# A chunked delta-rule inverse: its transposed form by transposes and copies in place of a second product

### What does this kernel compute?

```python
A = jnp.where(strict, jnp.einsum('bhnid,bhnjd->bhnij', k_beta, k) * dmask, 0.0)
T = lax.linalg.triangular_solve(eye + A, jnp.broadcast_to(eye, A.shape), left_side=True, lower=True)
u = T @ v_beta
w = T @ (k_beta * jnp.exp(decay)[..., None])
...
def step(S, inp):
    u_n, w_n, qk_n, qd_n, kd_n, gl_n = inp
    v_new = u_n - w_n @ S
    o_n = qd_n @ S + qk_n @ v_new
    S = S * gl_n[..., None, None] + jnp.einsum('bhck,bhcv->bhkv', kd_n, v_new)
    return S, o_n
```

### What was edited?

At levels 0 to 4 the second product (`hb(h, 2)`, the one for part 1) is left out. X is grown from the first product alone. Then PE transposes the new X of each head into `hb(h, 2)`, and the result is copied to part 1 of `Xb`: heads 0 and 1 by ACT, heads 2 and 3 by DVE. The next level waits for these copies. Level 5 makes only the second product, as before. The transposes stand on PE behind the work that lies between two levels; the copies of ACT stand ahead of its work for the next chunk.

```diff
@@ -864,6 +864,7 @@
         q_, k_, v_ = 0, HEADS, 2 * HEADS
         ADA0 = 4
         lv = lambda t, l, h: (t * LV + l) * HEADS + h
+        tv = lambda t, l, h: (t * (LV - 1) + l) * 2 + h
         state_of = lambda t: 1 if t == PTILES else 0
         col = lambda n, t, h: gcol[:, n, t, h:h + 1]
 
@@ -975,13 +976,20 @@
                     pe.wait_ge(on["g_S"], t * HEADS)
                 for h in range(HEADS):
                     if l:
-                        pe.wait_ge(on["g_X"], lv(t, l - 1, h) + 1)
+                        pe.wait_ge(on["g_Xa" if h < 2 else "g_Xd"], tv(t, l - 1, h % 2) + 1)
                     pe.matmul(hb(h, 0), Lneg[x][:, l, h, :], Xb[:, x, h, 0, :], start=True, stop=True).then_inc(on["g_P"], 1)
                 for h in range(HEADS):
                     pe.wait_ge(on["g_Pb"], lv(t, l, h) + 1)
                     if l < LV - 1:
-                        pe.matmul(hb(h, 1), Xb[:, x, h, 1, :], Pb[:, h, :], start=True, stop=True)
-                    pe.matmul(hb(h, 2), Pb[:, h, :], Xb[:, x, h, 1, :], start=True, stop=True).then_inc(on["g_XX"], 1)
+                        pe.matmul(hb(h, 1), Xb[:, x, h, 1, :], Pb[:, h, :], start=True, stop=True).then_inc(on["g_XX"], 1)
+                    else:
+                        pe.matmul(hb(h, 2), Pb[:, h, :], Xb[:, x, h, 1, :], start=True, stop=True).then_inc(on["g_XX"], 1)
+
+            def turn_X(t, l):
+                x = t % 2
+                for h in range(HEADS):
+                    pe.wait_ge(on["g_X"], lv(t, l, h) + 1)
+                    pe.transpose(hb(h, 2), Xb[:, x, h, 0, :], ident[:]).then_inc(on["g_XT"], 1)
 
             def state(t):
                 x, st = t % 2, state_of(t)
@@ -1040,20 +1048,25 @@
                 level(t, 0)
                 if more:
                     turn_kq(n)
+                turn_X(t, 0)
                 level(t, 1)
                 if more:
                     decay_rows(n)
+                turn_X(t, 1)
                 level(t, 2)
                 if t:
                     turn_o(t - 1)
+                turn_X(t, 2)
                 level(t, 3)
                 if more:
                     scores(n)
+                turn_X(t, 3)
                 level(t, 4)
                 if more:
                     gram(n)
                 if t:
                     ada_columns(t - 1)
+                turn_X(t, 4)
                 level(t, 5)
                 if more:
                     turn_A(n)
@@ -1110,6 +1123,10 @@
                 for h in range(HEADS):
                     act.wait_ge(on["g_P"], lv(t, l, h) + 1)
                     act.activation(Pb[:, h, :], hb(h, 0), ACT.Copy).then_inc(on["g_Pb"], 1)
+                if l < LV - 1:
+                    for h in range(2):
+                        act.wait_ge(on["g_XT"], (t * (LV - 1) + l) * HEADS + h + 1)
+                        act.activation(Xb[:, t % 2, h, 1, :], hb(h, 2), ACT.Copy).then_inc(on["g_Xa"], 1)
 
             def keep_V(t):
                 for h in range(HEADS):
@@ -1284,15 +1301,21 @@
                 dve.tensor_tensor(QK[:, n % 2, :, :], h4(6), EB[:], ALU.mult).then_inc(on["g_QK"], 1)
 
             def grow_X(t, l):
-                x, lo = t % 2, 0 if l < LV - 1 else 1
+                x, i = t % 2, 0 if l < LV - 1 else 1
                 for h in range(HEADS):
                     dve.wait_ge(on["g_XX"], lv(t, l, h) + 1)
                     if l:
                         dve.wait_ge(on["g_X"], lv(t, l - 1, h) + 1)
                     else:
                         dve.wait_ge(on["g_X0"], t * 2 + 2)
-                    src = ps[h][:, P:3 * P].rearrange("p (x c) -> p x c", x=2)
-                    dve.tensor_tensor(Xb[:, x, h, lo:2, :], Xb[:, x, h, lo:2, :], src[:, lo:2, :], ALU.add).then_inc(on["g_X"], 1)
+                    if i:
+                        dve.wait_ge(on["g_Xa"], tv(t, l - 1, 1) + 1)
+                        dve.wait_ge(on["g_Xd"], tv(t, l - 1, 1) + 1)
+                    dve.tensor_tensor(Xb[:, x, h, i, :], Xb[:, x, h, i, :], hb(h, 1 + i), ALU.add).then_inc(on["g_X"], 1)
+                if not i:
+                    for h in range(2, HEADS):
+                        dve.wait_ge(on["g_XT"], (t * (LV - 1) + l) * HEADS + h + 1)
+                        dve.tensor_copy(Xb[:, x, h, 1, :], hb(h, 2)).then_inc(on["g_Xd"], 1)
 
             def right_sides(t):
                 dve.wait_ge(on["g_vp"], t + 1)
```

More of the change, by code:

```diff
@@ L50 @@
     "g_X", "g_X0", "g_XX", "g_Xm", "g_init", "g_kS", "g_kdec", "g_kv", "g_mix", "g_n", "g_oT",
-    "g_ob", "g_pool", "g_qd", "g_row", "g_sc", "g_sc2", "g_so", "g_vp", "gate_T", "gate_act", "gate_d", "gate_dve",
+    "g_ob", "g_pool", "g_qd", "g_row", "g_sc", "g_sc2", "g_so", "g_vp", "g_XT", "g_Xa", "g_Xd", "gate_T", "gate_act", "gate_d", "gate_dve",
     "gate_exp", "gate_g", "gate_ln", "gate_sum", "gate_x", "gates", "glu_mix", "glu_sig", "h2_scale", "h_hi",
```

### What does the profiler show before the change?

The page is one execution under the profiler, slowest core; times in us unless marked ns, Lnnn a source line. Parts: engine busy times, 40 slices in busy tenths (PEclk is TensorE's granted clock), DMA queues, the critical chain, the costliest instruction groups (busy, mean ns, idle before and its releaser), DMA issues.

```text
span 1766.1 us, 25689 instructions
## 1 busy us (share of the span) xinstructions
PE 1568.9 (89%) x9409; PEld 1435.9 (81%) x9409; DVE 909.8 (52%) x1511; ACT 490.5 (28%) x1169; POOL 407.5 (23%) x563
## 2 busy tenths in 40 slices
PE   5897898989886799848879899999999999999994
PEld 3797898979776699737659798998989989899882
DVE  5425566443464467525662545355363462644658
ACT  4531333343443355323443120211202112011110
POOL 4888876600221122113430000000000000000012
PEclk9898999999898899869989999999999999999997
DMA  9221333333333422182115210201202112011112
GB/s 319 74 82 50 97 96 88 105 120 96 114 72 73 123 95 91 7 140 82 71 54 174 71 61 23 59 24 47 71 12 59 42 29 71 23 49 48 28 44 79
DMA packets 139037, 135.25 MB, mean 77 GB/s; under 512 B 14289, under 2 KB 113105, under 8 KB 138961
## 3 DMA queue, kind: packets, MB, share of 16 engines
q1 hardware_dynamic: 135760, 121.48, 24.7%
q10 hardware_dynamic: 2880, 11.72, 1.6%
q0 software_dynamic: 320, 1.05, 0.2%
HBM read 109.54 MB, written 23.51 MB: 75 GB/s over the span
## 4 chain that ended last, share of the span: by engine, by line
PE 43%; DVE 3%; issue 2%; POOL 1%; DMA 1%; ACT 0%; POOLq 0%; DVEq 0%; ACTq 0%; SPq 0%
PE bank L233 29%; PE bank L1681 14%; DMA wraw<-w_up 1%; DVE dtmp L1758 1%; DVE acc L1814 1%; POOL xt L1572 0%; DVE stat L1826 0%; DVE acc L1762 0%; DVE stat L1512 0%; ACT hp L1472 0%; DVE wlo L223 0%; DVE xt L1533 0%; ACT whi L218 0%; POOL rstd L1557 0%; DVE otmp L1530 0%
## 5 line engine op out<-in xcount | busy, mean ns | idle before, releaser
L233 PE MATMUL bank<-hT_hi,whi 128*128 128x384 f32 x1512 | 496.7, 329 | 19.6 <-DVE wlo L223 15.5
L233 PE MATMUL bank<-hT_hi,wlo 128*128 128x384 f32 x1512 | 495.1, 327 | 0.0
L233 PE MATMUL bank<-hT_lo,whi 128*128 128x384 f32 x1512 | 494.8, 327 | 0.0
L233 PEld LDWEIGHTS bank<-hT_hi,whi 128*128 128x128 f32 x1512 | 285.7, 189 | 22.3 <-issue 11.9
L233 PEld LDWEIGHTS bank<-hT_lo,whi 128*128 128x128 f32 x1512 | 285.8, 189 | 0.5
L233 PEld LDWEIGHTS bank<-hT_hi,wlo 128*128 128x128 f32 x1512 | 285.5, 189 | 0.0
L1758 DVE TENSOR_TENSOR dtmp<-bank,g2r 128x512 f32<-128x512 f32 (+1 forms) x198 | 135.3, 686 | 132.6 <-PE bank L1681 132.6
L1663 POOL TENSOR_SCALAR rstd<-stat 128x1 f32<-128x1 f32 (+1 forms) x9 | 11.8, 1313 | 767.6 <-DVE stat L1830 767.6
L1681 PE MATMUL bank<-wd_hi,hid_hi 128*128 128x512 f32 (+1 forms) x396 | 160.4, 405 | 13.7 <-DVE dtmp L1758 13.7
L223 DVE TENSOR_TENSOR wlo<-wraw,whi 128x1024 fp32r<-128x1024 f32 (+1 forms) x73 | 88.8, 1219 | 144.2 <-ACT whi L218 143.9
L1681 PE MATMUL bank<-wd_lo,hid_hi 128*128 128x512 f32 (+1 forms) x396 | 156.4, 395 | 0.0
(11 more groups left out here) (360 smaller groups left out, 2582.9 us busy)
## 6 DMA issues: line engine op xcount, KB each, us to landing
wada<-w_ada SPq DMA_DIRECT2D x12, 2048.0 KB, 14.2
wraw<-w_up SPq DMA_DIRECT2D x44, 512.0 KB, 3.8
wraw<-w_down SPq DMA_DIRECT2D x22, 512.0 KB, 3.5
wraw<-w_in SPq DMA_DIRECT2D x21, 512.0 KB, 4.2
rows<-convrow ACTq DMA_DIRECT2D x16, 577.5 KB, 3.0
stg<-rows SPq DMA_DIRECT2D x9, 768.0 KB, 4.7
xall<-x_prompt SPq DMA_DIRECT2D x8, 512.0 KB, 6.6
wraw<-w_out SPq DMA_DIRECT2D x8, 512.0 KB, 4.1
```

The source lines that it names most:

```text
L233: last = nc.tensor.matmul(ps[banks[c]][:, 0:cw], w[:, slot, k * P:(k + 1) * P], a[:, k, c0:c0 + cw], start=(k == 0 and n == 0), stop=(k == ...
```

### How long did it take before?

| | before |
|---|---|
| time, median of three (lowest to highest) | 1773.69 us (1767.19 to 1774.83) |
| time of the profiled execution, its span | 1767.71 us, 1766.1 us |
| PE busy | 1568.9 us, 89% |
| DVE busy | 909.8 us, 52% |
| ACT busy | 490.5 us, 28% |
| granted TensorE clock, mean | 0.95 |
| from 623 to 654 us, in the chunk loop: PE, DVE, ACT busy | 31.00, 21.91, 16.64 us of 31.00 |
| from 465 to 752 us: PE's idle time before L931, until the stg load | 33.8 us, in two waits |

### What happened to the run time?

The kernel now needs 0.88% more time.

The changed kernel takes 1787.71 us against 1770.57 us (medians of seven executions each), a ratio of 1.0088 with a 95% interval of 1.0059 to 1.0116. A second comparison, with four executions of the changed kernel and fourteen of the kernel before, gave 1779.44 against 1766.40 us, 1.0072 (1.0048 to 1.0096). So the change costs 13 to 17 us. The first trace of the changed kernel caught an execution at a granted clock of 0.62 (2385.65 us), so all rows of the changed kernel come from a second trace of it, at 0.947.

What follows compares the result with a forecast made beforehand. The prediction took TensorE to set the pace before the change, but not after it, with held-back ScalarE work turning the gain round. 31 us lost less 6 gained gave 25 us more: 1799 us, range 1781 to 1815.

Steps and rivals of the forecast that it cites:

- ScalarE's work for the next chunk: Chunk stage: work after the transposed copies holds back the next copies of P, 3.9 us per chunk, 31 in eight.
- The gain on TensorE: Levels 0 to 4: 0.89 us of product out, 0.44 of transposes in; 0.13 of 0.44 us left per level, 6 in all.
- the hand-over from its filler: Between levels: transpose, copy (0.28 us) and signal (0.07) let the next level begin 0.76 us after TensorE's filler.
- both terms: Chunk stage: 31 us lost by held-back ScalarE work, less 6 us gained on TensorE, 25 us more.
- TensorE was the limit before: Undisturbed chunks: TensorE busy 31.00 of 31.00 us sets the pace; after the change it does not stay the limit.
- VectorE's extra copies: Chunk stage: VectorE's extra work still fits; no size given.
- The two long waits for the stg load: Chunk stage: the two long waits for the stg load stay; no size given.

### Why was the prediction right on the side and too high on the size?

**The main cause, forecast and shown.** The forecast was that ScalarE's work for the next chunk, now behind the transposed copies, comes when the next level has already begun and holds back the copies of P. It does. With this work alone put ahead of those copies the kernel took 1757.87 us instead of 1779.44, and the period of a chunk fell from 29.63 to 26.97 us. With ScalarE's order left alone and the transposes put ahead of TensorE's filler, which gives ScalarE the same room, it took 1757.03 us. A chunk took 27.27 us in the kernel before (1766.40 us in the same comparison). So all of the loss per chunk comes from the order in which ScalarE meets its work, not from the transposes. The Trainium skill, "TensorE: Matmul & The Clock Gate", section "Architectural detail: the array is 16× 32×32, not 1× 128×128", says that ACT and DVE are strict FIFOs. The trace agrees: at level 4 P was ready 0.52 us after the level's first weight load, and ScalarE took it up 1.42 us after it, when the decay ahead of it was done.

**Its size was too large: 31 us forecast, 21.3 measured.** The forecast had the copies of P held back by 0.7, 0.7, 1.2 and 1.3 us at four levels, 3.9 per chunk and 31 in eight chunks. Measured against the kernel with ScalarE's work put first, they are 0.41, 0.42, 0.90 and 0.94 us: 2.67 per chunk, 21.3 in eight (21.6 between the two kernels' times). Two readings of the step were off. The work was counted as lengths (squares 1.1, decay 1.6, the last group 1.7 us), but back-to-back ScalarE instructions overlap, and from the first start to the start of what follows they take 1.00, 1.48 and 1.52. And 0.57 us of it hides, not 0.38: the work starts 0.05 us ahead of the next level, as the second copy's end overlaps too, and P is not there until 0.52 us into it.

**The gain on TensorE was too large as well: 6 us forecast, 2.4 measured.** The forecast said that a level has one product of four heads less and four transposes more, which saves TensorE 0.44 us, that the hand-over from its filler (the work between two levels) over transpose and copy to the next level costs 0.76 us, and that 0.13 of the 0.44 us is left. The hand-over took 0.80 to 0.81 us (635.83 to 636.64), so that levels 1 to 4 won 0.08 to 0.13 each. Level 0 lost 0.12 us with ScalarE out of the way, a wait that the forecast did not have: TensorE's filler there writes into a bank that VectorE empties first (the copy of the conditioning row, 0.68 us), and with the level's products shorter by 0.89 us it starts 0.25 us late. In all, five levels and the level-5 product took 18.42 us against 18.72 before, 0.30 us per chunk.

**Not foreseen: the ninth chunk, 9 us the other way.** Eight chunks of 2.36 us make 19 us. But the kernel before stands still for some 8 us in its ninth chunk, on three engines at once, and runs at half clock (0.50) behind it; its ninth chunk took 32.8 and 32.3 us in two traces, that of the changed kernel 23.9. 21.3 - 2.4 - 9 = 10 us, and the measured 13.0 us (8 to 17 by its interval) hold that and a few us of scatter outside the chunks. Why the engines stand still is open, and the changed kernel had such a stretch in one of its two traces, so the 9 us can't be put down to the change. The time forecast, 1799 us, was 11 us above the 1787.71 measured; 3 of them come from its starting value, 1773.69 us, where seven executions gave 1770.57. With both terms rightly sized (19 us) it would still have been 6 us above the 13.0 of the second comparison. The same stretch seems to be most of what the reordered kernels win over the kernel before: their chunks are shorter by 0.3 us, eight times 2.4 us, and they win 8.5 to 9.4.

**What held.** TensorE was the limit before (31.00 of 31.00 us busy) and is none after (27.74 of 30.00). VectorE's extra copies fitted, as forecast. The two long waits for the stg load stayed (33.8 us before, 34.4 after). A fall of TensorE's clock was no part of it: 1.00 in the undisturbed chunks of both, with 20 transposes per chunk among the products of the changed kernel. The Trainium skill, "TensorE: Matmul & The Clock Gate", section "Part 4: PE-mode transpose", says that transposes don't count as busy for the clock in the same way. No run here shows that by itself, as products lie between the transposes.

### What carries over to other kernels?

When an engine in the middle of a chain gets a new link to carry, look at what stands behind the new link in its program, not only at how busy it is: ScalarE was busy 16 of 31 us and still cost 21 us, because 1 to 1.5 us of unurgent work stood between two urgent copies. Put unurgent work into the wait that ends latest (here behind the copies of P, while TensorE multiplies), and reckon it from start to start. Taking work off a saturated engine gives back only what the new dependency does not take: of 0.44 us per level 0.06 was left. Before two variants a few us apart are compared, look in both traces for stretches in which all engines stand still; one of 8 us can hide or feign the effect. TensorE's idle time can understate its waits (here 2.26 us against 4.1): read the waits of its weight loads beside it.

### What did the runs show of the hardware?

- An f32 product of 128x128 by 128 columns is two matmul records in the trace and holds TensorE for 0.22 us at full clock (eight records in 0.89 us, L979); an f32 transpose of the same size is one record and holds it for 0.11 us (four in 0.44, L966).
- From a transpose's weight load to the start of the next engine's copy 0.42 us pass, and from the first of ScalarE's two copies to the weight load that waits for them 0.39; the wait shows as "issue" and not as a wait for ScalarE.
- Three engines stood still together for 7 to 9 us, in the same level in two executions of one program, after two slow stores had been issued; a transfer of 0.02 MB on the instruction queue took 6.4 us there instead of 0.9. With one pair of stores a chunk later, the changed kernel's trace had a stretch of 4 us where the trace without that edit had none, and its time was 5.4 us longer. The cause is open.
